# A decoder trunk on one core: gated attention and sparse-attention products in one block

**Profiler page.** One profiled execution on the slowest core, in us unless ns is written; L12 is line 12 of the kernel. 1 busy time (PEld: TensorE's weight loads), 2 busy tenths in 40 slices (PEclk: granted clock), 3 DMA queues, 4 the chain that ended last, 5 costly groups with the idle time before them and its releaser, 6 DMA issues. The chain is left out here.

```text
span 3334.4 us, 47484 instructions
## 1 busy us (share of the span) xinstructions
PE 3056.7 (92%) x19518; PEld 2806.1 (84%) x19533; DVE 1547.4 (46%) x2263; ACT 913.1 (27%) x1419; POOL 134.3 (4%) x98
## 2 busy tenths in 40 slices
PE   8999889799999999995899785699979999999999
PEld 7998866599999999994699773455569999999998
DVE  4399354643323323334799636454243332332332
ACT  3155154332211111222221322365123320110110
POOL 0021100000000000000121000001200000000000
PEclk9999899899999999997899757899889999999999
DMA  5447154311111111121111001233621111111111
GB/s 155 126 137 259 50 164 158 105 49 44 44 44 44 47 48 44 40 86 33 45 45 44 2 15 38 95 98 108 217 96 44 44 47 48 44 41 47 44 45 70
DMA packets 274335, 246.38 MB, mean 74 GB/s; under 512 B 29112, under 2 KB 248185, under 8 KB 272129
## 3 DMA queue, kind: packets, MB, share of 16 engines
q1 hardware_dynamic: 260316, 198.94, 19.8%
q10 hardware_dynamic: 9894, 32.66, 2.9%
q0 software_dynamic: 4000, 13.11, 1.1%
HBM read 216.09 MB, written 62.44 MB: 84 GB/s over the span
## 5 line engine op out<-in xcount | busy, mean ns | idle before, releaser
L235 PE MATMUL ps<-h_given,w_parts_given 128*128 128x352 f32 x6048 | 979.8, 323 | 0.0
L235 PEld LDWEIGHTS ps<-h_given,w_parts_given 128*128 128x128 f32 x6048 | 979.0, 188 | 0.0
L235 PE MATMUL ps<-hidden_ffn,w_parts_given 128*128 128x352 f32 x4176 | 685.1, 326 | 21.6 <-DVE w_parts_given L211 21.6
L235 PEld LDWEIGHTS ps<-hidden_ffn,w_parts_given 128*128 128x128 f32 x4176 | 683.2, 190 | 22.6 <-issue 22.5
L211 DVE TENSOR_TENSOR w_parts_given<-w_given,w_parts_given 128x1024 fp32r<-128x1024 f32 (+2 forms) x154 | 181.9, 1181 | 626.9 <-ACT w_parts_given L207 626.9
L207 ACT ACTIVATE w_parts_given<-w_given 128x1024 fp32r<-128x1024 f32 (+2 forms) x154 | 157.9, 1026 | 915.9 <-PE ps L235 870.4
L1840 DVE TENSOR_TENSOR home<-home,ps 128x1056 f32<-128x1056 f32 (+1 forms) x64 | 80.3, 1254 | 431.4 <-PE ps L235 407.0
L732 DVE SCALAR_TENSOR_TENSOR yT<-uT,taps,yT 128x1024 f32<-128x1024 f32 x120 | 153.0, 1275 | 0.0
L2302 DVE TENSOR_SCALAR_CACHE_REDUCE dv_new<-work,key_value 128x1024 uint8<-128x1024 f32 (+4 forms) x160 | 144.4, 916 | 7.1 <-DMA gvS<-const_chunk_inside 7.1
L235 PE MATMUL ps<-h_given,w_parts_cd 128*128 128x352 f32 x864 | 138.4, 323 | 0.0
L235 PEld LDWEIGHTS ps<-h_given,w_parts_cd 128*128 128x128 f32 x864 | 138.3, 188 | 0.0
(11 more groups left out here) (432 smaller groups left out, 3483.9 us busy)
## 6 DMA issues: line engine op xcount, KB each, us to landing
w_given<-in_w_ffn_gate SPq DMA_DIRECT2D x44, 512.0 KB, 3.8
w_given<-in_w_ffn_up SPq DMA_DIRECT2D x44, 512.0 KB, 3.8
kv_early<-in_cache_dsa_kv SPq DMA_DIRECT2D x60, 256.0 KB, 3.8
w_given<-in_w_ffn_down SPq DMA_DIRECT2D x32, 448.0 KB, 3.8
w_ab<-in_w_in_ab SPq DMA_DIRECT2D x26, 512.0 KB, 4.4
w_cd<-in_w_in_cd SPq DMA_DIRECT2D x20, 512.0 KB, 3.9
x_spill<-home SPq DMA_DIRECT2D x2, 4224.0 KB, 13.5
home<-x_spill SPq DMA_DIRECT2D x2, 4224.0 KB
```

The costliest lines, as they stand in the source:

```text
L235: last = pe.matmul(S.ps[:, j * 1536 + at:j * 1536 + at + size], w[:, k, j, :], x[:, k, t:t + size], start=k == 0 and n == 0, stop=k == kt ...
```

**Old kernel.**

| engine | busy us | share of the span | instructions |
|---|---|---|---|
| PE | 3056.7 | 92% | 19518 |
| PEld | 2806.1 | 84% | 19533 |
| DVE | 1547.4 | 46% | 2263 |
| ACT | 913.1 | 27% | 1419 |
| POOL | 134.3 | 4% | 98 |

**Task.**

```python
cq, ck, cv, c_lr, c_gate, dq, dk, dv, iq, ik, iw = split_cols(h @ w_in, CD_SPLITS)
log_a = jax.nn.log_sigmoid((c_lr @ wa2 + ba).astype(F32)) / GLA_TAU
o_c, s_c = gla_chunked(cq * GLA_DK ** -0.5, ck, cv, log_a, s0)
o_c = rmsnorm(o_c, gla_g) * jax.nn.silu(c_gate)
dq, dk = rmsnorm(dq, qn), rmsnorm(dk, kn)
o_d = attend_selected(dq, dk, dv, top_k(indexer_scores(iq, iw, ik), 256))
merged = jnp.concatenate([o_c, o_d], axis=-1) @ w_out
```

**Change tried.**

`big_products` becomes `gla_products`, which makes only GLA's queries, keys and values, beside the first 13 rounds of the thresholds. Everything up to the mask moves into one block, `gla_beside_products`. There the other products (six pairs of feature tiles, two groups of values of 256 columns each) are cut into units of one PSUM bank: a unit is the 24 matmuls of one third of a feature tile's tokens, or of one token tile's values. Units stand on TensorE between the steps of GLA (`GlaSample`, `GlaPrompt`, whose methods hold the instructions of the functions before) and of the gates (`GlaGates`: squares now on ScalarE, the sigmoid's product on GpSimd). The other 19 rounds and `LeftOut` stand on VectorE between the same steps. Buffers of GLA are carved out of tiles that the products fill later; the values and the mask take over the tiles of GLA's values and decays.

```diff
...
+class MixedWeights:
+    FIRST = 4
+    AT = (CQ, CQ + 2 * P, CV, CV + 2 * P, DK_ + 2 * P, CG, CG + 2 * P, DV_, DV_ + 2 * P, DQ, DQ + 2 * P, DK_)
+    FILLS = {5: 10, 6: 0, 7: 2, 10: 4, 11: 6, 12: 8}
+    def __init__(self, nc, S, ctx):
+        self.W = Weights(nc, ctx, "cd")
+        self.w = S.d["w_in_cd"][0].rearrange("(k p) m -> p k m", p=P)
+    def load(self, sp, n, j):
+        at = self.AT[n - 1] + j * P
+        self.W.load(sp, j, n, KD, self.w[:, :, at:at + P])
+    def high(self, act, n, j):
+        act.wait_ge(self.W.loaded[j], n * 16)
+        act.activation(self.W.parts.hi[:, :, j, :], self.W.raw[:, :, j, :], ACT.Copy).then_inc(self.W.hi_made[j], 1)
+def gla_products(nc, S, mixed, gT, gvS, bT, passed, keys):
...
         @block.sync
         def _(sp):
-            load_weight_pairs(sp, W, KD, 1, *w_pairs(w, CQ))
-            decays.load(sp)
-            load_weight_pairs(sp, W, KD, 2, *w_pairs(w, CQ), there=1)
-            load_weight_pairs(sp, W, KD, 6, *w_pairs(w, CG), before=2)
-            load_weight_pairs(sp, W, KD, 2, *w_pairs(w, CV), before=8)
+            for n in range(1, mixed.FIRST + 2):
+                for j in range(2):
+                    mixed.load(sp, n, j)
+                if n == 1:
+                    decays.load(sp)
         @block.tensor
         def _(pe):
                     multiply_one(pe, S, W, j, i, S.h)
                     if 2 * i + j < 3:
                         decays.multiply(pe, 2 * i + j)
-            multiply_pairs(pe, S, W, KD, 6, S.h, before=2)
             pe.wait_ge(decays.z_ready, 3)
-            value_products(pe, S, W, vps, v_product, v_kept, 2, 8, token_tile)
+            value_products(pe, S, W, vps, v_product, v_kept, 2, 2, token_tile)
...
@@ -2533,344 +2548,558 @@
         def _(dve):
             keys.start(dve)
             dve.wait_ge(decays.loaded, 48)
-            for i in range(keys.BITS):
+            for i in range(keys.FIRST):
                 keys.round(dve, i, passed)
                 if i in (2, 4, 6):
                     decays.keep(dve, (i - 2) // 2)
-                if i == 10:
+                if i == 9:
                     decays.sums(dve)
-            keys.end(dve)
...
+class Units:
...
+    def features(self, pe, n, u):
+        (j, c), W, S = divmod(u, 3), self.mixed.W, self.S
+        at, t, size = PIECES[c]
+        if c == 0:
+            pe.wait_ge(W.lo_made[j], n + 1)
+        if self.made >= 2:
+            pe.wait_ge(self.kept, self.made - 1)
+        for k in range(KD):
+            for i, (w, x) in enumerate(passes(W.parts, S.h)):
+                last = pe.matmul(self.ps[:, self.made % 2, 0:size], w[:, k, j, :], x[:, k, t:t + size], start=k == 0 and i == 0, stop=k == KD - 1 and i == 2)
+        last.then_inc(self.done, 1)
+        self.made += 1
+    def values(self, pe, n, t):
+        W, S = self.mixed.W, self.S
+        rows = P if t < QT else TS
+        if t == 0:
+            for j in range(2):
+                pe.wait_ge(W.lo_made[j], n + 1)
+        pe.wait_ge(self.kept, self.made - 1)
+        for k in range(KD):
+            for i, (x, w) in enumerate(passes(S.h, W.parts)):
+                last = pe.matmul(self.ps[0:rows, self.made % 2, 0:GW], token_tile(0, t, x[:, k, :]), w[:, k].rearrange("p j c -> p (j c)"),
+                                 start=k == 0 and i == 0, stop=k == KD - 1 and i == 2)
+        last.then_inc(self.done, 1)
+        self.made += 1
+    def keep_features(self, act, n, u):
+        (j, c) = divmod(u, 3)
+        at, t, size = PIECES[c]
+        act.wait_ge(self.done, self.saved + 1)
+        act.activation(self.S.home[:, self.mixed.FILLS[n] + j, t:t + size], self.ps[:, self.saved % 2, 0:size], ACT.Copy).then_inc(self.kept, 1)
+        self.saved += 1
+        if c == 2 and n < len(self.mixed.AT):
+            self.mixed.high(act, n + 1, j)
+    def keep_values(self, act, n, t):
+        rows, g = P if t < QT else TS, n - 8
+        act.wait_ge(self.done, self.saved + 1)
+        act.activation((self.dvS[:, t] if t < QT else self.dv_new)[0:rows, g * GW:(g + 1) * GW], self.ps[0:rows, self.saved % 2, 0:GW], ACT.Copy).then_inc(self.kept, 1)
+        self.saved += 1
+        if t == QT:
+            for j in range(2):
+                self.mixed.high(act, n + 1, j)
...
+class GlaGates:
...
+    def square(self, act, h):
+        if h >= 2:
+            act.wait_ge(self.summed, h - 1)
+        act.activation(self.sq[:, h % 2, :], self.gT[:, h, :], ACT.Square).then_inc(self.squared, 1)
...
+    def weigh(self, pool, h):
+        pool.wait_ge(self.opened, h + 1)
+        pool.tensor_tensor(self.cg[:, h, :], self.cg[:, h, :], self.sig[:, h % 2, :], ALU.mult).then_inc(self.weighed, 1)
...
+BESIDE = (((6, 1), (6, 2)), ((6, 3), (6, 4)), ((6, 5), (7, 0)), ((7, 1), (7, 2)), ((7, 3), (7, 4)), ((7, 5),), ((8, 0), (8, 1), (8, 2)), ((8, 3), (8, 4)))
+KEPT_GATES = 18
+def gla_beside_products(nc, S, mixed, gT, gvS, bT, dv_new, passed, keys):
     with ExitStack() as ctx:
...
         @block.sync
         def _(sp):
+            new.load(sp)
+            gla.load(sp)
+            for j in range(2):
+                mixed.load(sp, 6, j)
+            new.store(sp)
+            for n in (7, 8):
+                for j in range(2):
+                    mixed.load(sp, n, j)
+            gla.store(sp)
+            for n in range(9, 13):
+                for j in range(2):
+                    mixed.load(sp, n, j)
+            sp.wait_ge(new.stored, 16 * N_SEQ)
+            sp.wait_ge(gla.stored, 32)
         @block.tensor
         def _(pe):
+            units.features(pe, 5, 0)
+            units.features(pe, 5, 1)
+            new.scores(pe)
+            units.features(pe, 5, 2)
+            new.outputs(pe)
+            new.new_keys(pe, 0)
+            units.features(pe, 5, 3)
+            new.new_keys(pe, 1)
+            units.features(pe, 5, 4)
+            pe.wait_ge(new.finished, 2)
+            gla.scores(pe, 0)
+            units.features(pe, 5, 5)
+            units.features(pe, 6, 0)
+            for c in range(QT):
+                gla.outputs(pe, c)
+                if c + 1 < QT:
+                    gla.scores(pe, c + 1)
+                for n, u in BESIDE[c]:
+                    if n < 8:
+                        units.features(pe, n, u)
+                    else:
+                        units.values(pe, n, u)
+            pe.wait_ge(gla.outs_kept, QT)
+            pe.wait_ge(gla.stepped, QT + 1)
+            gates.total(pe, 0)
+            units.values(pe, 8, 5)
+            gates.total(pe, 1)
+            units.values(pe, 8, 6)
+            gates.total(pe, 2)
+            units.values(pe, 8, 7)
+            units.values(pe, 8, 8)
+            gates.total(pe, 3)
             for t in range(QT + 1):
+                units.values(pe, 9, t)
+            for n in (10, 11, 12):
+                for u in range(6):
+                    units.features(pe, n, u)
         @block.scalar
         def _(act):
+            new.exponentials(act)
+            units.keep_features(act, 5, 0)
+            gla.last_decays(act)
+            gla.exponentials(act, 0)
+            units.keep_features(act, 5, 1)
+            units.keep_features(act, 5, 2)
+            new.keep_outputs(act)
+            units.keep_features(act, 5, 3)
+            gla.exponentials(act, 1)
+            units.keep_features(act, 5, 4)
+            gla.keep_turned(act, 0)
+            units.keep_features(act, 5, 5)
+            act.wait_ge(new.stored, 16 * N_SEQ)
+            units.keep_features(act, 6, 0)
+            for c in range(QT):
+                if c + 2 < QT:
+                    gla.exponentials(act, c + 2)
+                if c + 1 < QT:
+                    gla.keep_turned(act, c + 1)
+                for n, u in BESIDE[c][:len(BESIDE[c]) - (2 if c == QT - 1 else 0)]:
+                    if n < 8:
+                        units.keep_features(act, n, u)
+                    else:
+                        units.keep_values(act, n, u)
+            act.wait_ge(gla.outs_kept, QT)
+            act.wait_ge(gla.states, QT)
+            act.wait_ge(gla.stepped, QT + 1)
+            act.wait_ge(gla.stored, 32)
+            act.wait_ge(new.finished, 2)
+            gates.square(act, 0)
+            units.keep_values(act, *BESIDE[QT - 1][-2])
+            gates.square(act, 1)
+            units.keep_values(act, *BESIDE[QT - 1][-1])
+            gates.logarithm(act, 0)
+            gates.square(act, 2)
+            units.keep_values(act, 8, 5)
+            gates.logarithm(act, 1)
+            gates.square(act, 3)
+            units.keep_values(act, 8, 6)
+            gates.logarithm(act, 2)
+            units.keep_values(act, 8, 7)
+            units.keep_values(act, 8, 8)
+            gates.logarithm(act, 3)
+            for h in range(GLA_H):
+                gates.root(act, h)
+            units.keep_values(act, 9, 0)
+            act.wait_ge(units.kept, KEPT_GATES)
+            for t in range(1, QT + 1):
+                if t < 5:
```

(238 more changed lines are left out.)

378 lines of the change are left out of this document (143 added, 235 removed).

**Outcome.** Change in run time: -1.4%.

The changed kernel takes 3288.65 us (median of four, 3283.88 to 3298.15) against 3334.91 us for the kernel before (median of four, 3333.41 to 3343.59): a ratio of 0.9860, 95% interval 0.9831 to 0.9889. That is 46 us, or 1.4%, faster; 86 us were forecast, and the time lies above the range. The profiled execution took 3298.15 us, the longest of the four; the part that was changed begins 10.7 us later in it than in the profile before, a difference that arises in the first layer, whose code is the same.

A forecast was written before the change was run, and what follows sets the result against it. The prediction took TensorE's work at the full clock, 312 us, to bound three stretches that took 428 us. The 116 us saved, less 30 us idle, gave a gain of 86 us: 3249 us, range 3226 to 3272 us.

The forecast's parts named there:

- the products would keep the clock near full and fill the waits: In GLA's stretch: units of product hold TensorE's clock near full and fill GLA's waits, saving at most 116 us.
- The other way out that it named: GLA's short matmuls hold the clock near 0.56 through the units beside them; gain gone, 3350 us; slower had chance 0.03.
- 312 us of TensorE at the full clock: TensorE's work over the three stretches: 195.4 us, 60 us for GLA and gates, 56.7 us for two value groups.
- 30 us for all that stays idle: Taken off the 116 us for the block's start, late weight splits, gates waiting for GLA's states, and the mask's end.
- VectorE's end: In the new block: VectorE nearly fills up, about 230 us against about 255 us of PE; mask's end within 30 us.
- three other waits: Start before the first chunk, weights split after a value group is kept (about 5 us, twice), gates waiting for GLA's states.

**Why the forecast had the right side and the wrong size.**

**What made the kernel faster.** In the kernel before, the chunks of gated attention kept TensorE busy without a listed wait (76.1 us, from 1892.8 to 1968.9 us), but at the lower clock, 1.2 GHz, and TensorE waited around them, for the gates and for weights. Product units placed between the steps bring the clock up and fill the waits: the eight chunks, with 16 units in them, took 104 us at a clock of 0.92. With the units taken out from the start and from between the chunks and run behind them, all else as changed, the kernel took 3351.2 us, above the 3337.8 us of the kernel before on the same chip, instead of 3288.65 us; in the traces the changed part took 442.7 us instead of 376.9 us. So the placing is worth about 60 us, more than the whole gain of 46 us, and the rest of the change (fewer blocks, hidden weight loads, the mask's move) did not pay without it. What the rest would be worth without the costs that it brings, a threshold round in each chunk and 18.9 us of waiting at the end, is not shown. The forecast had this side right: it said that the products would keep the clock near full and fill the waits. The other way out that it named, a clock held near half through the units, did not come.

**Where the expected gain went.** The forecast was that 428 us become 342 us, that is 312 us of TensorE at the full clock and 30 us for all that stays idle. They became 377 us. The step that failed is VectorE's end: the forecast set about 230 us of work on VectorE against 255 us on TensorE, and let the end of the mask of keys share the 30 us with three other waits. The sum of work was near (239.6 us from 1753 to 2064 us), but not where the waits stand. VectorE took its operations in the order of the program. The norm's and the gates' operations were placed ahead of the last eight threshold rounds, and VectorE stood there 14.2 us until ScalarE had the norm's factors, then 5.2 us for GpSimd, then worked 11.5 us on four gatings that need 5.0 us alone. The mask behind the rounds ended so late that TensorE idled 18.9 us. With four of these rounds moved ahead of or between the gates' operations, and nothing else changed, the kernel took 3270.95 us, 17.7 us less, and TensorE's wait fell to 3.4 us. With two rounds moved into the block before instead, it took 3270.6 us; with both, 3271.6 us, because TensorE is then the last.

**The clock.** The second term that failed is TensorE's 312 us at the full clock. The stretch has 326.6 us of busy TensorE, 14.6 us more; 12.8 us of that are the feature units (151.2 us, against 138.4 us in one unbroken sequence before). Most of the slow units stand shortly behind idle time: the first two of the block, behind 6.4 us of it, took 10.1 us together, while two between chunks took 7.9 us. One stood behind GLA's short matmuls without idle time and took 6.1 us instead of about 4 us.

**The other waits** come to 31.4 us: 4.6 and 5.9 us for GLA's values, 6.4 us at the block's start, 6.3 us in the chunks, 4.4 and 3.8 us for split weights. They alone fill the 30 us that were to hold the mask's end as well, and that the sum is so near is partly luck, since the waits in the chunks were not on the forecast's list. The account closes: 312 + 14.6 + 31.4 + 18.9 = 376.9 us, as measured, against the forecast's 342. Behind the block, the matmuls of the next norms took 19.4 us instead of 16.5 us, at a clock of 0.80 instead of 0.86, and the rest of the kernel lasted 1232.7 us instead of 1228.6 us.

What is open: the 22 us between the kernel with four rounds moved (3270.95 us) and the forecast (3249 us) are put down by the trace alone to TensorE's clock (14.5 us more of busy time), to the waits (4.9 us more) and to the part behind the block (2.3 us); no run took those away.

**What to carry to other kernels.**

When two stages are merged, write down each engine's queue in order with the time at which every operand comes, not only its sum of work: an engine that waits with work behind it can end late even when it has time to spare. Here VectorE was busy for 292 of the 377 us, and its mask still ended 15.9 us behind the last product. Put independent work ahead of operations that wait on another engine's chain. The Trainium skill, in Perfetto Trace Analysis, Optimization Strategy, says that regimes with different most-contended engines may gain from being interleaved; this case agrees, since a chunk of 13.0 us took up two units, 7.9 us together, where a chunk with the same work on VectorE and no unit took 13.4 us.

**What the runs showed of the hardware.**

The four gatings on VectorE (L2923) read two operands from SBUF, as do the products that GpSimd makes at the same time. In the changed kernel they took 1247 ns at least and 3482 ns in the median, with GpSimd at 2976 ns in the median; in the kernel with rounds moved ahead of them they ran after GpSimd had ended, at 1240 ns, with GpSimd at 2484 ns in the mean. One line each, of the changed kernel and of the one with rounds moved ahead of the gates (duration in ns: least, median, most):

```profile
L2923 DVE TENSOR_TENSOR home<-home,gT x4: 1247/3482/3524, 1951.7 to 1962.0; 128x1056 f32<-128x1056 f32 x4
```

```profile
L2923 DVE TENSOR_TENSOR home<-home,gT x4: 1237/1240/1241, 1957.7 to 1961.2; 128x1056 f32<-128x1056 f32 x4
```

So the four products handed to GpSimd cost VectorE 6.75 us (11.50 - 4.75) where the two met. The rounds moved beside them were not free either: three of their updates lost about 3 us together. The same meeting is seen in a round: an update of thresholds (L2315) that takes 0.16 us took 2.30 us beside a GpSimd subtraction that began 0.1 us before it and lasted 2.40 us:

```profile
1806.82 2.40 POOL L212 TENSOR_TENSOR w_parts_cd<-w_cd,w_parts_cd 128x1024 fp32r<-128x1024 f32 x1 [29.25 <-ACT w_parts_cd L2494]
...
1806.94 2.30 DVE L2315 SCALAR_TENSOR_TENSOR key_value<-key_too_few,key_value 128x3 int32<-128x3 int32 x1
```

Not every operation pays: the compares of the rounds (L2303), which sum up what they find, kept their time, 1.13 us, beside such subtractions in the changed kernel, while the update behind one of them (L2315), with two operands again, took 1.35 us:

```profile
1970.37 4.67 POOL L212 TENSOR_TENSOR w_parts_cd<-w_cd,w_parts_cd 128x1024 fp32r<-128x1024 f32 x2 [9.44 <-ACT w_parts_cd L2494]
...
1972.65 1.13 DVE L2303 TENSOR_SCALAR_CACHE_REDUCE gvS<-work,key_value 128x896 uint8<-128x896 f32 x1
...
1973.72 1.35 DVE L2315 SCALAR_TENSOR_TENSOR key_value<-key_too_few,key_value 128x4 int32<-128x4 int32 x1
```

The Trainium skill, in SBUF — State Buffer, Who interferes with whom, says that a VectorE instruction with two SBUF inputs contends with a GpSimd one that reads SBUF, and that the ports they share are an exclusive lock. The trace agrees: the update of 2.30 us ended at 1809.24 us, when the subtraction ended (1809.22 us), and the gatings that met a GpSimd product lasted 3.48 us, near the 2.5 us of a product and their own 1.25 us together.
